# Merge tiles and output tiles wait for their own token block, not for all 32 tiles

### What does this kernel compute?

```python
h = _rmsnorm(x, norm_g[l])
proj = jnp.einsum('bsd,dn->bsn', h, w_in[l])
a_u, a_v, a_gate, b_qkv, b_gate, g_a, g_b = jnp.split(proj, split_pts, axis=-1)
ya = _gmlp_sgu(a_u, a_v, a_ws[l], a_bs[l], ...) * jax.nn.silu(a_gate)     # branch A
ya = jnp.einsum('bsc,cd->bsd', ya, w_oa[l])
yb = _dilated_mixture(b_qkv, ...)                                         # branch B
yb = jnp.einsum('bsc,cd->bsd', yb * jax.nn.silu(b_gate), w_ob[l])
merged = jax.nn.sigmoid(g_a) * ya + jax.nn.sigmoid(g_b) * yb
x = x + jnp.einsum('bsd,de->bse', merged, w_out[l])
```

### What does the change do?

The third product of a merge tile waits until the `yaT` tiles of its own token block are written (count 29 + g), and an output tile until the `mT` tiles of its token block are (count 29 + i // 4). The generator's `ready` of both kinds changes with them. The other waits on `ya_ok` 32 stay.

```diff
     def mix(self, j, g):
-        c1 = self.op("c1", "T", 4.32, 0, ((last.kind, last.i + 1), ("ya", 31)), take=3, spare=1, p=j, g=g)
+        c1 = self.op("c1", "T", 4.32, 0, ((last.kind, last.i + 1), ("ya", 28 + g)), take=3, spare=1, p=j, g=g)
...
     def last(self, tc):
-        fo = self.op("fo", "T", 3.46, 0, (("mt", 32), ("wo", 2)), take=2, spare=2, t0=tc)
+        fo = self.op("fo", "T", 3.46, 0, (("mt", 29 + tc // 4), ("wo", 2)), take=2, spare=2, t0=tc)
...
                     if n == 2:
-                        q.wait_ge(S["ya_ok"], 32)
+                        q.wait_ge(S["ya_ok"], 29 + one.g)
...
             elif kind == "fo":
-                q.wait_ge(S["mt_ok"], 32)
+                q.wait_ge(S["mt_ok"], 29 + i // 4)
```

### What did one profiled run look like?

One profiled execution on the slowest core, in us unless ns is written; L12 is line 12 of the kernel. 1 busy time (PEld: TensorE's weight loads), 2 busy tenths in 40 slices (PEclk: granted clock), 3 DMA queues, 4 the chain that ended last, 5 costly groups with the idle time before them and its releaser, 6 DMA issues.

```text
span 988.3 us, 20459 instructions; the slowest of 8 cores (982.0 to 988.3 us)
## 1 busy us (share of the span) xinstructions
PE 920.8 (93%) x7162; PEld 525.6 (53%) x7264; DVE 645.7 (65%) x926; ACT 508.8 (51%) x930; POOL 141.7 (14%) x174
## 2 busy tenths in 40 slices
PE   1659989999999999999999999899999999999898
PEld 1335655675656765666756585454444444444343
DVE  5566897567866578765687687877877633333333
ACT  3557986557766658665576746644333322222100
POOL 1000000000000000000001000103454433433100
PEclk9969999999999999999999999999999999999999
DMA  8935441221311213212216312001122294542187
GB/s 217 246 105 152 109 107 23 44 55 22 66 34 33 55 26 58 48 33 44 44 23 104 63 29 55 1 1 53 33 44 38 33 217 110 111 92 64 47 303 269
DMA packets 34179, 79.33 MB, mean 80 GB/s; under 512 B 3744, under 2 KB 4896, under 8 KB 34080
## 3 DMA queue, kind: packets, MB, share of 16 engines
q0 software_dynamic: 15072, 26.61, 17.4%
q1 hardware_dynamic: 16560, 42.49, 12.9%
q10 hardware_dynamic: 2448, 8.91, 2.9%
HBM read 87.83 MB, written 16.78 MB: 106 GB/s over the span
## 4 chain that ended last, share of the span: by engine, by line
PE 85%; ACT 5%; issue 4%; DVE 3%; DMA 3%; POOL 0%; ACTq 0%; DVEq 0%; SPq 0%; another core or an unknown queue 0%; POOLq 0%
PE pb L853 19%; PE pb L959 14%; PE pb L871 13%; PE pb L945 11%; PE pb L907 8%; PE pb L967 6%; PE pb L898 4%; PE pb L926 4%; PE pb L883 3%; DMA xt<-xo 2%; PE pb L859 2%; DVE hb L1089 1%; ACT junk L988 1%; PE pb L844 1%; PE pb L936 1%
## 5 line engine op out<-in xcount | busy, mean ns | idle before, releaser
L853 PE MATMUL pb<-hTo,wr 128*128 128x512 bf16 x728 | 177.6, 387 | 5.3 <-DVE hTo L1095 1.8
L997 ACT ACTIVATE sq<-pb 128x512 bf16<-128x512 f32 (+1 forms) x120 | 70.1, 584 | 124.5 <-PE pb L853 124.3
L853 PEld LDWEIGHTS pb<-hTo,wr 128*128 128x128 bf16 x768 | 71.7, 99 | 79.7 <-issue 7.5
L1013 ACT ACTIVATE E<-pb 128x512 bf16<-128x512 f32 x192 | 102.9, 591 | 21.7 <-PE pb L883 21.4
L945 PE MATMUL pb<-hTo,wr 128*128 128x512 bf16 x501 | 110.1, 379 | 0.6
L871 PE MATMUL pb<-wr,hTo 128*128 128x128 bf16 x1536 | 107.4, 221 | 0.8 <-ACT E L1013 0.8
L765 POOL DMA_DIRECT2D wr<-w_in x68 | 36.6, 541 | 498.2 <-PE pb L853 281.9
L871 PEld LDWEIGHTS pb<-wr,hTo 128*128 128x128 bf16 x1536 | 97.8, 120 | 5.5 <-issue 1.3
L1104 DVE SCALAR_TENSOR_TENSOR kT<-pb,cf,lr 128x512 bf16<-128x512 f32 (+1 forms) x72 | 70.8, 984 | 40.5 <-ACT lr L1005 39.8
L1003 ACT ACTIVATE lr<-pb,cf 128x512 f32<-128x512 f32 (+1 forms) x120 | 81.1, 676 | 13.4 <-remote 6.7
L1139 DVE TENSOR_TENSOR acc<-pb,acc 128x512 f32<-128x512 f32 x64 | 70.8, 1107 | 25.0 <-PE pb L898 24.8
(11 more groups left out here) (84 smaller groups left out, 1370.9 us busy)
## 6 DMA issues: line engine op xcount, KB each, us to landing
wr<-w_in POOLq DMA_DIRECT2D x68, 256.0 KB, 4.4
xt<-xo SPq DMA_DIRECT2D x16, 512.0 KB, 13.6
gates<-gs SPq DMA_DIRECT2D x32, 256.0 KB, 2.2
xt<-xh SPq DMA_DIRECT2D x16, 512.0 KB, 4.1
gl<-gates SPq DMA_DIRECT2D x32, 256.0 KB, 2.9
xf<-xo ACTq DMA_DIRECT2D x16, 512.0 KB, 5.7
out<-ot SPq DMA_DIRECT2D x16, 512.0 KB, 5.4
Wv<-w_in POOLq DMA_DIRECT2D x2, 1024.0 KB, 15.0
```

Source lines behind the costliest of these rows:

```text
L853: ins = tn.matmul(ps[:, 0:one.n], w[:, kc, :], src[:, kc, one.t0:one.t0 + one.n], start=(kc == 0), stop=(kc == 7))
L1013: sc.activation(self.E[i % NE][:, h].rearrange("p b c q -> p (b c q)"), self.bank[one.src.banks[h][1]][:], AF.Exp, scale=8.0).then_inc(S[" ...
```

### How long did it take before?

| | |
|---|---|
| time, median of 3 | 989.28 us |
| profiled execution, its own time | 989.38 us |
| its span (slowest core, core 6) | 988.3 us |
| spans of the eight cores | 982.0 to 988.3 us |
| TensorE busy | 920.8 us, 93% |
| VectorE, ScalarE, GpSimd busy | 65%, 51%, 14% |
| chain that ended last | TensorE 85% of the span |
| `ug` tiles, line 945 | to about 784 us |
| `c1` tiles, line 959 | about 784 to 925 us |
| `fo` tiles, line 967 | 927.6 to 984.8 us |

### What was expected?

TensorE was taken to set the pace in the last third. Removing two pauses and the low clock, 1.5 + 2.8 + 1.9 = 6.2 us, gave 989.3 - 6.2 = 983.1 us, range 981.6 to 985.2.

### What happened to the run time?

New time over old: 0.9935, so faster.

The changed kernel takes 982.62 us (median of 4 runs, 982.43 to 982.78), the kernel before 989.1 us in the runs beside it: ratio 0.9935, 95% interval 0.9918 to 0.9953, 6.5 us less. The forecast was 983.1 us with a range of 981.6 to 985.2.

A forecast was written before the change was run, and what follows sets the result against it.

The forecast's parts named there:

- Both inputs are there in time: At both stage starts: yaT's first block is there before 787.6 us, mT write 29 before merge products end at 924.8.
- The saved time isn't given back: Merge and output stages: PSUM free, same weights, TensorE order kept; 1.5 us returning for weights or gates would give 984.6 us.
- The way to a slower kernel: Merge stage: changed bank or queue order makes TensorE wait some 2 us per block, near 999 us; chance of slower 0.02.
- The pauses, 1.5 + 2.8 = 4.3 us: TensorE's waits for yaT before the first merge tile's third product, 1.5 us, and mT before output, 2.8 us, both go.
- The low clock, 1.9 us: Behind the second pause: first 22 output matmuls take 6.59 us against 4.7; without the pause the 1.9 us lost go.
- The chance of faster: Whole kernel: faster by over 0.2% 0.95, within 0.2% 0.03, slower by over 0.2% 0.02.

### Why was the prediction right, and which term was off?

**The main cause.** From the first matmul of branch A's tiles on, TensorE was busy without a break but for two pauses, of 1.5 and 2.8 us, each a wait for all 32 tiles of an input of which the next tile needed only its own token block. With both waits narrowed, the stretch from the first matmul of branch A's tiles to the end fell from 317.67 to 311.62 us (medians of eight cores that agree within 0.35). One at a time: with only the merge tiles' wait narrowed the merge stage (from its first matmul to the first output matmul) fell from 142.56 to 140.91 us, and narrowing the output tiles' wait as well brought it to 138.13. The remaining 1.65 us, 56.69 to 55.04, is the output stage itself (from its first matmul to its last), whose first matmuls had run at half the clock. 1.65 + 2.78 + 1.65 = 6.1 us. The medians of the times differ by 6.5; in the profiled executions the spans differ by 6.9, of which 0.9 is the moment at which the slowest core reached these stages (670.7 against 669.8 us), in code that isn't changed.

**Both inputs are there in time: right.** It was argued that the tiles of the first block are long written when they are due. After the change TensorE waits for neither; the third product of the first merge tile starts at 786.77 us, ahead of the last `yaT` write at 787.49, and the first output matmul at 922.32, ahead of the last `mT` write at 923.48.

**The saved time isn't given back: right.** No new wait for weights, gates, PSUM or residual rows appeared; the chain runs through 138.13 us of merge and 55.27 us of output matmuls. The way to a slower kernel, a worse order from the generator, didn't come about: only ScalarE's order moved, two `xf` loads behind one pair of tanh, and with the semaphore waits alone, in the old order, both stages took the same 138.13 and 55.04 us.

**The pauses, 1.5 + 2.8 = 4.3 us: right in kind, 0.1 short.** The merge stage fell by 142.56 - 138.13 = 4.43.

**The low clock, 1.9 us: right that it would go, 0.25 too large, and its reason was wrong.** The size came from 22 matmuls recorded in 6.59 us, against 214 ns each; the stage lengths over all 256 matmuls give 56.69 - 55.04 = 1.65. Most of the difference is one of reading: the 6.59 us end with the whole 379 ns of the last of the 22, where 214 is the distance from one start to the next, so 0.17 us too much was taken as lost. The step that failed is its reason. The prediction had the low clock as the price of the 2.8 us pause, so that it should go with that pause and stay with it. With the merge tiles' wait alone narrowed, the pause ahead of the output tiles kept its 2.6 us and the clock stayed full on all eight cores; that kernel took 986.04 us where 987.6 had been expected. With 7 extra matmuls (1.5 us) in the first merge tile in place of the first pause, the clock was low again on eight of eight cores and the output stage took 56.7 us; with 14 extra (3.0 us), on one of eight. So the same pause costs 1.65 us or nothing by the moment at which it falls. The prediction's total didn't suffer, since the change removes the pause, and with no pause there the clock stayed full on all eight cores.

This bears on how the two halves of the change add up. The merge tiles' half gave 3.3 us by stages (1.65 + 1.66), the output tiles' half 4.4 (2.77 + 1.65), together 7.7, where both take 6.1: either one removes the 1.65 us of low clock, and it can go only once.

**The chance of faster.** 0.95 was given on waits that the rows showed to end with the named tile and nothing else; the ratio's interval ends at 0.9953, well clear of no change.

### What carries over to other kernels?

A wait on a stage's full count, where the next stage's first tile needs one block, costs the bounding engine, once per stage, the latency of the last tile's chain less the work that it can still do meanwhile (here 2.8 us ahead of the output tiles, and 1.65 ahead of the first merge tile, two of whose three products didn't need the input); look for single waits of a microsecond or more on that engine at each change of stage, and check that the tiles which the next stage needs first are also written first. Behind such a pause look at the granted clock too, and book what it costs as a term that may or may not be there: it isn't a property of that wait, and a change that only moves the pause can win or lose it. Compare stage by stage when the start of the stages scatters over the cores by more than the gain.

### What did the runs show of the hardware that was not expected?

A pause of TensorE of 2.6 us can be followed by half clock or by none of it, and the same place behaves alike on most cores. The trace of before holds a second case of it. At about 627 us each core waits 2.9 us for ScalarE; here core 4 and core 6, 620 to 640 us, with the clock in the third column from the end:

```profile
PE pb L920 <- ACT vg L1041: 2.9, 1, 2.9
```

```profile
620.00:640.00 20.00, 17.08 (x101) 8.45 (x99) 17.08 (x36) 11.34 (x19) 1.36 (x3) 1.00 0.00 1
```

```profile
620.00:640.00 20.00, 17.08 (x81) 7.65 (x80) 16.42 (x34) 12.87 (x19) 1.82 (x3) 0.91 0.00 1
```

The wait is the same, and core 4 keeps the full clock while core 6 has 0.91 over the 20 us: a share of 2 x 0.09 at half clock, 3.6 us by the rounded figure. Seven of the eight cores of before have it there.

By the Trainium skill's page "TensorE: Matmul & The Clock Gate", section "What's actually happening", the gate knows two rates, and its activity monitor runs freely, not in step with the kernel, so that the moment of a change of clock depends on how the work lies against it. The runs fit both: behind the pause the granted clock is 0.50 or 1.00 and a matmul takes up to 634 ns, or at most 380, and moving the pause by 1.5 us switches the low clock on for all eight cores and by another 1.5 us off for seven.

Why the cores, which reach this point up to 6 us apart, still lie alike at the output stage is shown in part. In the first 80 us of the kernel the granted clock changes several times; its last rise there, core 6 of before:

```profile
77.00:77.90 0.90, 0.90 (x11) 0.90 (x10) 0.40 (x1) 0.24 (x1) 0.53 (x1) 0.50 0.47 182
78.10:79.00 0.90, 0.90 (x7) 0.41 (x5) 0.69 (x2) 0.72 (x2) 0.00 (x0) 1.00 1.07 378
```

This rise comes between 70.8 and 78.5 us on the cores of the eight traces. From it to the first `ug` matmul it is 592.3 to 593.5 us on 61 of the 64 cores, so most of the scatter lies ahead of the rise, and counted from it the pause comes at nearly the same moment on each core. The three exceptions, 595.1 to 595.5 us, include the one core with the low clock in the kernel with 14 extra matmuls (595.4 us). What sets the moment at which the clock falls stays open beyond that.
